# Gated linear attention in one stage, with both directions on TensorE's halves, and later stores in local attention

### What does this kernel compute?

```python
c = GLA_CHUNK                                  # 64
cum = jnp.cumsum(log_a, axis=3)                # log_a = log_sigmoid(lr @ w2 + b2) / 16
q_dec = q * jnp.exp(cum)                       # q is scaled by dk ** -0.5
k_inv = k * jnp.exp(-cum)
scores = jnp.where(causal, jnp.einsum('bhntd,bhnsd->bhnts', q_dec, k_inv), 0.0)
o_intra = jnp.einsum('bhnts,bhnsv->bhntv', scores, v)
k_tail = k * jnp.exp(cum_last - cum)
chunk_kv = jnp.einsum('bhnsd,bhnsv->bhndv', k_tail, v)
chunk_decay = jnp.exp(cum_last[:, :, :, 0, :])
state = dec[..., None] * state + kv            # scan over chunks
o_inter = jnp.einsum('bhntd,bhndv->bhntv', q_dec, states)
return (o_intra + o_inter)
```

### Which lines change?

`gla_prep` and `gla_loop` become one stage, `gla_mixer` (tiles gm_). Its tables q_dec, k_inv, k_tail and the decays stay in SBUF and no longer pass through DRAM. The preparation is cut into eight units (head, direction) of seven steps. Four units are done ahead of the loop, the other four between its first 16 rounds. The loop has 32 rounds: 16 chunks for heads 0 and 1, then 16 for heads 2 and 3, a forward and a backward chunk in each round. The two chunks have opposite parity, and the matmuls of one use one half of TensorE's rows or columns, those of the other the other half; they are issued alternately. The mask reads PSUM directly, the state has two buffers, the first chunk of each pair of heads has no state product, and k_inv and k_tail are made by GpSimd. A `recycle` (semaphores cleared and a barrier) stands ahead of the stage. In `window_blocks` the store of a unit's output stands four iterations behind SyncE's row instead of two.

```diff
@@ -540,13 +540,13 @@
                         sp.dma_start(mk[:, 0, :], mask[P:2 * P, 0:P]).then_inc(c_in, 16)
                         sp.dma_start(mk[:, 1, :], mask[0:P, 2 * P:3 * P]).then_inc(c_in, 16)
                         sp.dma_start(sk[:], row_of(sink)).then_inc(sk_in, 16)
-                for u in range(U + 2):
+                for u in range(U + 4):
                     if u < U:
                         sp.wait_ge(r_ok, u + 1)
                         sp.dma_start(q2[u % QB][DA:DA + 1, :].bitcast(F32), mr[u % 2][:].bitcast(F32)).then_inc(row_in[u % QB], 16)
-                    if u >= 2:
-                        n, g = units[u - 2]
-                        sp.wait_ge(o_ok, u - 1)
+                    if u >= 4:
+                        n, g = units[u - 4]
+                        sp.wait_ge(o_ok, u - 3)
                         sp.dma_start(out[n * P:(n + 1) * P, g * G4 * DA:(g + 1) * G4 * DA], ot[u % 2][:]).then_inc(o_out[u % 2], 16)
                 for b in range(2):
                     sp.wait_ge(o_out[b], 16 * (U // 2))
@@ -2016,291 +2016,329 @@
...
-def gla_prep(nc, ident, qk_t, lr_t, w2, b2, resets, qd, ki, kl, dec):
...
-def gla_loop(nc, qd, ki, kl, dec, v, keep, out):
...
+def gla_mixer(nc, ident, qk_t, lr_t, w2, b2, resets, keep, v, out):
...
+    NQ, HP, PW = GH * P, 2, 2 * GV
+    X2 = range(2)
+    units = [(h, d) for h in range(GH) for d in X2]
+    lag = [0, 2, 4, 6, 0, 2, 5, 8]
+    SLOTS_, FILL = 7, 13
+    work = {}
+    for x in range(len(units)):
+        for s in range(SLOTS_):
+            work.setdefault(lag[x] + s - (FILL if x < 4 else 0), []).append((x, s))
+    for t in work:
+        work[t].sort()
+    rounds = 2 * NG
+    VB = 4
+    of = lambda r: divmod(r, NG)
+    chunk = lambda d, r: of(r)[1] if d == 0 else NG - 1 - of(r)[1]
+    half = lambda d, r: slice((chunk(d, r) % 2) * GC, (chunk(d, r) % 2 + 1) * GC)
+    ups = lambda r: r + 1 - (r + 1) // NG
...
+        az, cum, dif, e1, e2, kt_ = ([st.sb(f"{n}{d}", [P, S]) for d in X2] for n in ("az", "cum", "dif", "e1", "e2", "kt"))
+        qd, ki = ([st.sb(f"{n}{d}", [P, GH, S]) for d in X2] for n in ("qd", "ki"))
+        kl = [st.sb(f"kl{d}", [P, S // P, NQ]) for d in X2]
+        de = [st.sb(f"de{d}", [P, GH, NG]) for d in X2]
+        kp, sm = ([st.sb(f"{n}{b}", [P, HP * GC], t) for b in X2] for n, t in (("kp", I32), ("sm", F32)))
+        stt = [[st.sb(f"S{b}{d}", [P, PW]) for d in X2] for b in X2]
+        vt = [st.sb(f"v{b}", [P, PW]) for b in range(VB)]
+        ot = [st.sb(f"o{b}", [P, PW]) for b in X2]
+        p_k = [[st.ps(f"k{b}{d}", [P, BANK]) for d in X2] for b in X2]
+        p_o, p_s, p_z, p_t = (st.ps(n, [P, BANK]) for n in ("o", "s", "z", "t"))
...
             @block.gpsimd
...
+                def prep(x, s):
+                    h, d = units[x]
+                    if s != 4:
+                        return
+                    gp.wait_ge(qk_in[h % 2], 32 * (h // 2 + 1))
+                    gp.wait_ge(e2_s, x + 1)
+                    gp.tensor_tensor(ki[d][:, h, :], ki_in[h % 2][:], e2[x % 2][:], ALU.mult).then_inc(ki_s, 1)
+                    gp.wait_ge(e3_s, x + 1)
+                    if x >= 2:
+                        gp.wait_ge(t_mm, 2 * (x - 1))
+                    gp.tensor_tensor(kt_[x % 2][:], ki_in[h % 2][:], dif[x % 2][:], ALU.mult).then_inc(kt_s, 1)
...
             @block.tensor
...
+                def prep(x, s):
+                    h, d = units[x]
+                    if s == 0:
+                        for hf in X2:
+                            n = 2 * x + hf
+                            if n:
+                                te.wait_ge(az_s, n)
+                                te.wait_ge(min_s, n)
+                            te.matmul(p_z[:], wp[d][:, h * P:(h + 1) * P], lr_t[:, hf * BANK:(hf + 1) * BANK], start=True, stop=True).then_inc(z_mm, 1)
+                    if s == 6:
+                        te.wait_ge(kt_s, x + 1)
+                        for hf in X2:
+                            n = 2 * x + hf
+                            if n:
+                                te.wait_ge(kl_s, n)
+                            for j in range(4):
+                                c = (hf * 4 + j) * P
+                                tr = te.transpose(p_t[:, j * P:(j + 1) * P], kt_[x % 2][:, c:c + P], ident)
+                            tr.then_inc(t_mm, 1)
+                def scores(r):
+                    g, i = of(r)
+                    if i == 0:
+                        te.wait_ge(qd_s, 4 * g + 4)
+                        te.wait_ge(ki_s, 4 * g + 4)
+                    if r:
+                        te.wait_ge(sm_s, r)
+                    for j in range(HP):
+                        for d in X2:
+                            c, h = slice(chunk(d, r) * GC, (chunk(d, r) + 1) * GC), g * HP + j
+                            mm = te.matmul(p_s[half(d, r), j * GC:(j + 1) * GC], ki[d][:, h, c], qd[d][:, h, c], start=True, stop=True)
+                    mm.then_inc(sc_s, 1)
+                def keys(r):
+                    g, i = of(r)
+                    if i == 0:
+                        te.wait_ge(kl_s, 2 * (4 * g + 4))
+                    if r >= 2:
+                        te.wait_ge(up_s, ups(r - 2))
+                    te.wait_ge(v_in[r % VB], 32 * (r // VB + 1))
+                    for j in range(HP):
+                        for d in X2:
+                            h, rows = g * HP + j, half(d, r)
+                            mm = te.matmul(p_k[r % 2][d][:, j * GV:(j + 1) * GV], kl[d][rows, chunk(d, r) // 2, h * P:(h + 1) * P],
+                                           vt[r % VB][rows, j * GV:(j + 1) * GV], start=True, stop=True)
+                    mm.then_inc(kv_s, 1)
+                def outputs(r):
+                    g, i = of(r)
+                    te.wait_ge(sm_s, r + 1)
+                    if r:
+                        te.wait_ge(oc_s, r)
+                        te.wait_ge(up_s, ups(r - 1))
+                    for j in range(HP):
+                        o = lambda d: p_o[half(d, r), j * GV:(j + 1) * GV]
+                        h = g * HP + j
+                        if i:
+                            for d in X2:
+                                c = slice(chunk(d, r) * GC, (chunk(d, r) + 1) * GC)
+                                te.matmul(o(d), qd[d][:, h, c], stt[r % 2][d][:, j * GV:(j + 1) * GV], start=True, stop=False)
+                        for d in X2:
+                            rows = half(d, r)
+                            mm = te.matmul(o(d), sm[r % 2][rows, j * GC:(j + 1) * GC], vt[r % VB][rows, j * GV:(j + 1) * GV], start=i == 0, stop=True)
+                    mm.then_inc(om_s, 1)
+                for t in sorted(work):
+                    if t < 0:
+                        for x, s in work[t]:
+                            prep(x, s)
+                scores(0)
+                keys(0)
+                for r in range(rounds):
+                    if r + 1 < rounds:
+                        scores(r + 1)
+                        keys(r + 1)
+                    for x, s in work.get(r, []):
+                        prep(x, s)
+                    outputs(r)
             @block.scalar
...
+                def prep(x, s):
+                    h, d = units[x]
+                    b = x % 2
+                    if s == 0:
+                        if x >= 2:
+                            act.wait_ge(la_s, x - 1)
+                        for hf in X2:
+                            act.wait_ge(z_mm, 2 * x + hf + 1)
+                            act.activation(az[b][:, hf * BANK:(hf + 1) * BANK], p_z[:], ACT.Abs, bias=bc[d][:, h:h + 1]).then_inc(az_s, 1)
+                    elif s == 1:
+                        act.wait_ge(az_s, 2 * x + 2)
+                        act.activation(az[b][:], az[b][:], ACT.Exp, scale=-1.0).then_inc(ex_s, 1)
+                        act.wait_ge(ex_s, x + 1)
+                        act.activation(az[b][:], az[b][:], ACT.Ln, bias=1.0).then_inc(ln_s, 1)
+                    elif s == 3:
+                        act.wait_ge(cum_s, x + 1)
+                        if x >= 2:
+                            act.wait_ge(qd_s, x - 1)
+                            act.wait_ge(ki_s, x - 1)
+                        act.activation(e1[b][:], cum[b][:], ACT.Exp, scale=1.0 / tau).then_inc(e1_s, 1)
+                        act.activation(e2[b][:], cum[b][:], ACT.Exp, scale=-1.0 / tau).then_inc(e2_s, 1)
+                        act.activation(de[d][:, h, :].rearrange("p (c a) -> p c a", a=1), ends(cum[b][:], d), ACT.Exp, scale=1.0 / tau).then_inc(de_s, 1)
+                    elif s == 4:
+                        act.wait_ge(dif_s, x + 1)
+                        act.activation(dif[b][:], dif[b][:], ACT.Exp, scale=1.0 / tau).then_inc(e3_s, 1)
+                    elif s == 6:
+                        for hf in X2:
+                            act.wait_ge(t_mm, 2 * x + hf + 1)
```

(160 more changed lines are left out.)

153 lines of the change are left out of this document (4 added, 149 removed).

### What did one profiled run look like?

One profiled execution on the slowest core, in us unless ns is written; L12 is line 12 of the kernel. 1 busy time (PEld: TensorE's weight loads), 2 busy tenths in 40 slices (PEclk: granted clock), 3 DMA queues, 4 the chain that ended last, 5 costly groups with the idle time before them and its releaser, 6 DMA issues. The chain is left out here.

```text
span 5880.4 us, 63120 instructions
## 1 busy us (share of the span) xinstructions
PE 4288.7 (73%) x22644; PEld 3348.0 (57%) x22644; DVE 2197.6 (37%) x3048; ACT 1401.0 (24%) x2390; POOL 923.4 (16%) x825
## 2 busy tenths in 40 slices
PE   6697874747799976489888846928888881456993
PEld 1696434746444446479866633428888880345662
DVE  1312325141688872411045343244344436531112
ACT  0111222101344441101012142124444443111121
POOL 0000000000244450000011000032222324201001
PEclk8797885868899998799999967969999895667996
DMA  5222003231000003322121225440101104256994
GB/s 201 85 84 68 7 11 119 93 112 41 13 3 2 4 1 113 138 78 87 69 72 61 69 83 132 116 142 32 39 32 39 34 27 176 100 187 243 332 325 161
DMA packets 375446, 548.62 MB, mean 93 GB/s; under 512 B 93333, under 2 KB 263013, under 8 KB 371989
## 3 DMA queue, kind: packets, MB, share of 16 engines
q1 hardware_dynamic: 360842, 504.54, 25.9%
q0 software_dynamic: 7568, 25.70, 1.2%
q10 hardware_dynamic: 6912, 16.78, 0.7%
HBM read 392.26 MB, written 154.58 MB: 93 GB/s over the span
## 5 line engine op out<-in xcount | busy, mean ns | idle before, releaser
L444 PE MATMUL in_ps_p<-in_wh,h 128*128 128x352 f32 (+1 forms) x1536 | 353.0, 316 | 26.9 <-DVE in_wl L458 26.9
L444 PE MATMUL out_ps_p<-out_wh,m 128*128 128x256 f32 (+1 forms) x1408 | 291.4, 306 | 60.5 <-DVE out_wl L458 60.5
L444 PE MATMUL rest__ps_p<-rest__wh,h 128*128 128x388 f32 x1024 | 266.5, 341 | 20.2 <-DVE rest__wl L458 20.2
L444 PEld LDWEIGHTS in_ps_p<-in_wh,h 128*128 128x128 f32 x1536 | 264.1, 191 | 27.5 <-issue 15.6
L444 PEld LDWEIGHTS out_ps_p<-out_wh,m 128*128 128x128 f32 x1408 | 231.4, 194 | 72.4 <-issue 43.4
L1876 PE MATMUL cg_ps_p<-h,cg_wh 128*128 128x512 f32 x768 | 249.5, 407 | 14.3 <-POOL cg_wl L1855 14.3
L3114 PE MATMUL ex_ps_g<-ex_wgu,ex_xt 128*128 128x256 f32 x1024 | 234.4, 388 | 26.9 <-DVE ex_xt L3165 13.6
L444 PE MATMUL in_ps_p<-in_wl,h 128*128 128x352 f32 (+1 forms) x768 | 242.3, 316 | 0.0
L1698 DVE TENSOR_REDUCE lq_nc<-lq_ps_f 128x1 f32<-128x512 f32 (+1 forms) x384 | 214.8, 585 | 55.0 <-PE lq_ps_f L1552 51.5
L1653 ACT ACTIVATE lq_p<-lq_ps_s 128x512 f32<-128x512 f32 x320 | 191.0, 598 | 178.0 <-PE lq_ps_s L1574 168.7
L3114 PEld LDWEIGHTS ex_ps_g<-ex_wgu,ex_xt 128*128 128x128 f32 x1024 | 195.7, 194 | 60.5 <-DVE ex_xt L3165 19.2
(11 more groups left out here) (562 smaller groups left out, 9549.0 us busy)
## 6 DMA issues: line engine op xcount, KB each, us to landing
ex_wgu<-in_moe_w_gate_dram SPq DMA_DIRECT2D x32, 1024.0 KB, 8.3
ex_wgu<-in_moe_w_up_dram SPq DMA_DIRECT2D x32, 1024.0 KB, 10.6
ex_wd<-in_moe_w_down_dram SPq DMA_DIRECT2D x32, 1024.0 KB, 9.0
ada_w<-in_w_ada_dram SPq DMA_DIRECT2D x12, 2048.0 KB
yb<-ex_y SPq DMA_DIRECT2D x32, 512.0 KB, 6.5
p<-in_o SPq DMA_DIRECT2D x8, 1760.0 KB, 7.2
rest__w<-in_w_in_dram SPq DMA_DIRECT2D x8, 1552.0 KB, 10.0
rest<-rest__o SPq DMA_DIRECT2D x8, 1552.0 KB, 6.8
```

What stands on the lines that cost most here:

```text
L444: mm = te.matmul(ps[n % NB][:, 0:cw], a, b, start=n_ == 0, stop=n_ == len(todo) - 1)
```

### How fast was the old version?

| | |
|---|---|
| time, median of 3 runs | 5903.38 us (5898.03 to 6092.71) |
| the profiled execution's own time | 5882.19 us |
| its span in the profile | 5880.4 us |
| TensorE clock granted, mean of full speed | 0.845 |
| busy: PE, PEld, DVE | 4288.7, 3348.0, 2197.6 us |
| busy: ACT, POOL | 1401.0, 923.4 us |
| DMA | 548.62 MB, mean 93 GB/s |

### Faster or slower?

Run time went down by 4.1%.

The changed kernel takes 5662.52 us, the median of 10 runs (5648.86 to 5666.89). The ratio to the kernel before is 0.9589, with a 95% interval of 0.9566 to 0.9613, so it is 4.1% faster. Ten runs of the kernel before have a median of 5921.6 us (5882.84 to 7949.8); some of them were disturbed, and the ratio is taken without those. The two profiled executions took 5882.19 and 5661.38 us.

A forecast was written before the change was run, and what follows sets the result against it. The prediction took GLA's loop as bound by TensorE, its preparation as mostly a ScalarE-VectorE chain, and local attention's TensorE as waiting for row transfers. 5903 - 158 (GLA) - 35 (local attention) = 5710 us, between 5650 and 5785.

The forecast's parts named there:

- The size of the linear attention's gain: Both GLA stages, preparation and loop: 407 us falls to 75 + 150 + 24 = 249 us, 158 less.
- The loop keeps 0.6 of its TensorE time, 4.7 us a round.: GLA loop: with forward and backward matmuls on opposite halves, 0.6 of 249 us of TensorE time remains, 150 us.
- the latent attention: Sign that halves can work together: there a 128x512 group on 128*64 weights costs 244 ns an instruction.
- Four units of preparation share the first 16 rounds for 1.5 us a round.: GLA loop, first 16 rounds: four preparation units share the engines, adding 1.5 us a round, 24 us.
- 13 staggered steps of 5.3 us, some 75 us with the first loads, stand ahead of the loop.: GLA preparation ahead of the loop: 13 steps at 37/7 = 5.3 us take 69 us, some 75 with first loads.
- The step that missed most: Local attention: stores two more iterations behind remove TensorE's 43.4 us of row waits; 35 us back, the rest to exponentials and maxima.
- The strongest rival: GLA: halves do not overlap, interleaved preparation blocks in-order engines; loop about 250 us plus 50, kernel 5843 us; within 2%: 0.11.

### Why the prediction held, and which of its steps did not

The forecast was 5710 us, between 5650 and 5785, and faster by over 2% with a chance of 0.87; measured were 5662.5 us, a ratio of 0.9589 (0.9566 to 0.9613). It summed 158 us less in the linear attention and 35 us less in the local attention.

**The main cause** is that the linear attention's loop fell from 258 us to the equivalent of 121 us (measured with all of the preparation moved ahead of it), mostly because the matmuls of the forward and the backward chunk sit on opposite halves of TensorE and run together. An estimate from the durations in late rounds: of the 137 us the outputs (state and masked-score products) make about 76, as two heads of two chunks took 4.6 us and now take 2.32, and keys and scores about 33. Another 23 are idle time of TensorE, 28 us in the loop before and 5 in the new one. The outputs need the right order for the overlap. With the same tiles, halves and waits, but the matmuls issued direction by direction, the kernel took 5751.9 us instead of 5662.5, a late round took 6.05 us instead of 3.77, and the stage took 340 us instead of 254. Two output instructions on one half last 0.575 us; four, two on each half, last 0.58. Key products overlap in either order: eight take 1.07 us, and took 1.92 us when all were on one half. So do masked-score products in a round without state products, 1.09 against 1.08 us for eight. What breaks the overlap of the outputs is therefore not the order alone but the state products in between, by their other shape or by adding into the same output; that stays open. No run put both chunks on one half within the new stage; the overlap is read from these durations. The page *TensorEngine Tiling (Array Packing)* of the Trainium skill, section Tiling Modes, says that different tiles can load weights and multiply in parallel; by that rule, the trace agrees, with 0.58 us for four instructions that in one half would need at least 0.96. The same section says that changing the mode, not just the tile, drains the engine: by that rule a pair that changes from 128*64 to 64*64 is dearer than one that does not, and the trace agrees, 0.575 us for two output instructions against 0.48 for two key products.

**The size of the linear attention's gain**, forecast as 158 us, measured 153.5 us. This closeness is luck: three terms were off, by errors that cancelled (83 + 106 + 65 us measured for the forecast's 75 of preparation and 174 of loop):

- *The loop keeps 0.6 of its TensorE time, 4.7 us a round.* Too cautious: undisturbed rounds take 3.77 us. The factor was a guess: the latent attention, named as the sign that halves overlap, had in the rows no rate of one half by itself. The order also halves the changes of shape; at the 0.095 us between 0.575 and 2 x 0.24 us for a pair, an estimate from these rows, that is about 0.4 of the 2.28 us that a round's outputs became shorter.
- *Four units of preparation share the first 16 rounds for 1.5 us a round.* Too little: those rounds take 106 us, 6.6 us each, which is 2.9 us a round more. Part of it is the clock, granted at 0.83 of full speed there and at 1.00 in the later rounds. TensorE stands still in this stretch before the gate products, 12.6 us in four waits, and of the four output groups behind one of them three took 1.12 us instead of 0.65.
- *13 staggered steps of 5.3 us, some 75 us with the first loads, stand ahead of the loop.* Measured 83 us, 6.4 a step. This step failed in its idea, not only in its size: staggering was to overlap the units, but with all eight units ahead of the loop they take 148 us, the same as the 149.5 us before. A unit costs 16.1 us. In 4.85 of them ScalarE waits for the gate product, which has a single PSUM bank, and VectorE frees that bank late because it waits for GpSimd to be done with a tile of two units before. What the preparation gains is only that half of it lies in the loop, and that is worth little: without it the kernel takes 5682.2 us, and the stage 15 us more.

**The step that missed most is the local attention**: 35 us forecast, 69 us measured between its first and last output. The mechanism was right. SyncE's stream holds the next unit's row behind a store whose output is made at the end of the unit, and with the store one iteration later than at first, the waits are gone as well (first to last output 191 us with the stores four iterations behind, 190 with three, 260 to 261 with two). Putting the stores back in the changed kernel gave 5735.2 us. The forecast took the waits, 43.4 us, as the upper bound and even left some for other limits. But TensorE's work behind them became shorter too. Behind one wait of 2.5 us the granted clock was 0.60 over the next 3.5 us. Over the whole stretch it rose from 0.87 to 0.98 with the waits gone, and the same 613 instructions kept TensorE busy for 182.7 us instead of 211.6. Its idle time fell from 48.7 to 8.5 us. 40 + 29 is the 69.

**The strongest rival**, halves that do not overlap where short row and column tiles alternate, was told apart by the run that issues the matmuls direction by direction: overlap is there, and it costs 86 us in the stage to lose it for the outputs, the lower clock of that run's first 16 rounds (0.71 against 0.87) included. The remaining 67 us of the 153.5 stay without it. Of these, key products and scores on two halves make about 33 us (per round 1.92 + 0.58 before, 1.07 + 0.39 after, times 32), the interleaving about 15. The interleaved preparation did not block the engines on balance, as the stage is 15 us longer without it. The rest (no copy of the scores, two state buffers, no stage border between preparation and loop, tables that stay in SBUF) was not taken apart.

### What carries over to other kernels?

Where a matmul uses only 64 rows or 64 columns, give its twin the other half and issue the two next to each other, grouped by shape: the second costs next to nothing, and grouping saves the changes of shape. A wait of TensorE of 2 to 3 us that comes back in every unit can be worth more than its own length, here 69 us for 43, since the work behind it can run at a lower clock; look at the granted clock right behind it before pricing it. In an engine's queue, do not put something that is ready late ahead of something that is needed next. Before you stagger a chain, look for the buffers that its links share: a PSUM bank that exists once, or a tile that another engine still reads two units later.

### What did the runs show of the hardware?

- Two instructions of 256 float32 columns on one half last 0.575 us when the shape changes at each pair; four on two halves last 0.58 us at the same clock.
- Eight key products took 1.07 us whether the halves alternated by two instructions or by four, and eight masked-score products 1.08 us in turns and 1.09 us direction by direction. With state products in between, the same masked-score products overlapped only in turns.
- After 2.5 us of idle TensorE, the granted clock was 0.60 of full speed over the next 3.5 us, and two matmuls of 128x512 took 1.91 us instead of 1.02.
- GpSimd's product of 128x1024 elements took 2.34 us where VectorE stood still, and up to 3.34 us where a VectorE product or scan ran beside it. VectorE's query product took 1.22 us when it had started 0.2 us ahead of GpSimd's, and 3.02 us when it started 0.4 us behind. The page *SBUF — State Buffer* of the Trainium skill, section Who interferes with whom, says that a VectorE instruction with two SBUF inputs contends with a GpSimd instruction that reads SBUF. The durations are in line with it, and in these cases the engine that had started first kept its usual time.
